# A macaron decoder layer on eight cores: loads in parts, down projections by column halves, mixer projections by halves, and folding, precasting and the last output projection placed elsewhere

**Profiler page.** How to read it: one execution, slowest core, us unless ns; L and a number is a source line. 1 busy time by engine, 2 the same in 40 slices (tenths; PEclk the granted TensorE clock), 3 DMA queues, 4 the chain that set the end, 5 groups by cost and what they waited for, 6 DMA issues and landing times.

```text
span 2399.1 us, 34357 instructions; the slowest of 8 cores (2377.8 to 2399.1 us)
## 1 busy us (share of the span) xinstructions
PE 2260.5 (94%) x11345; PEld 1125.0 (47%) x11504; DVE 1339.7 (56%) x1807; ACT 605.2 (25%) x1079; POOL 177.0 (7%) x273
## 2 busy tenths in 40 slices
PE   4899988989897999999999999999999999989997
PEld 2566653444444666444444444444444444434443
DVE  2222556757646888652256889753245788652213
ACT  3201341212541113341132102341133111441012
POOL 1121100100010120300010000200000000000001
PEclk9999999999999999999999999999999999999999
DMA  8799673632346795722271222442222112241222
GB/s 126 111 158 219 116 131 69 129 102 71 123 75 136 138 213 125 190 97 80 66 229 63 82 75 71 131 155 71 75 71 71 60 60 84 54 140 60 86 73 73
DMA packets 146456, 255.48 MB, mean 106 GB/s; under 512 B 22384, under 2 KB 93424, under 8 KB 146288
## 3 DMA queue, kind: packets, MB, share of 16 engines
q0 software_dynamic: 96464, 93.71, 22.8%
q1 hardware_dynamic: 49824, 159.57, 20.6%
HBM read 233.54 MB, written 65.08 MB: 124 GB/s over the span
## 4 chain that ended last, share of the span: by engine, by line
PE 90%; DMA 3%; DVE 2%; issue 2%; ACT 2%; SPq 0%; POOL 0%; ACTq 0%; DVEq 0%; POOLq 0%
PE bank L678 87%; PE bank L726 2%; DVE hT L895 1%; DMA wr<-ffn_w_up 1%; DMA wr<-w_in 1%; PE bank L734 1%; DMA wfold<-lnT 1%; DMA posb<-pos 0%; ACT sq L771 0%; ACT L783 0%; ACT rst L783 0%; ACT diag L826 0%; DVE lnT L1022 0%; SPq L1110 0%; DVE x L935 0%
## 5 line engine op out<-in xcount | busy, mean ns | idle before, releaser
L678 PE MATMUL bank<-hT,wr 128*128 128x512 bf16 (+1 forms) x7102 | 1419.5, 360 | 75.1 <-DVE hT L895 43.2
L678 PEld LDWEIGHTS bank<-hT,wr 128*128 128x128 bf16 x7200 | 705.8, 98 | 784.6 <-issue 95.9
L678 PE MATMUL bank<-actT,wr 128*128 128x512 bf16 (+1 forms) x3128 | 617.9, 357 | 4.9 <-ACT lnT L846 2.7
L915 DVE TENSOR_TENSOR actT<-bank,tmpf 128x512 bf16<-128x512 f32 (+1 forms) x396 | 251.4, 635 | 581.6 <-PE bank L678 535.2
L998 DVE SCALAR_TENSOR_TENSOR cacc<-ub,wh,cacc 128x1024 f32<-128x1024 bf16 (+1 forms) x424 | 530.3, 1281 | 0.0
L798 ACT ACTIVATE tmpf<-bank 128x512 f32<-128x512 f32 (+1 forms) x396 | 217.9, 551 | 1200.6 <-PE bank L678 1198.6
L678 PEld LDWEIGHTS bank<-actT,wr 128*128 128x128 bf16 x3168 | 308.3, 97 | 308.8 <-issue 5.5
L935 DVE SCALAR_TENSOR_TENSOR x<-bank,x 128x512 f32<-128x512 f32 (+1 forms) x288 | 182.1, 633 | 250.6 <-PE bank L678 246.4
L771 ACT ACTIVATE sq<-x 128x512 bf16<-128x512 f32 (+1 forms) x288 | 152.5, 575 | 135.4 <-DVE x L935 112.9
L895 DVE SCALAR_TENSOR_TENSOR hT<-x,vecs_sb,rst 128x512 bf16<-128x512 f32 (+1 forms) x216 | 138.4, 689 | 15.7 <-ACT rst L786 15.7
L1100 POOL DMA_DIRECT2D outT<-x x72 | 38.7, 542 | 1159.6 <-DVE x L904 1157.4
(11 more groups left out here) (63 smaller groups left out, 606.7 us busy)
## 6 DMA issues: line engine op xcount, KB each, us to landing
wr<-wc_ffn_g SPq DMA_DIRECT2D x56, 512.0 KB, 3.8
wr<-wc_ffn_u SPq DMA_DIRECT2D x56, 512.0 KB, 4.5
wr<-wc_ffn_d SPq DMA_DIRECT2D x48, 512.0 KB, 3.7
x<-xT POOLq DMA_DIRECT2D x48, 256.0 KB, 17.2
outT<-x POOLq DMA_DIRECT2D x48, 256.0 KB, 4.6
wr<-ffn_w_gate POOLq DMA_DIRECT2D x23, 512.0 KB, 13.5
wr<-ffn_w_up POOLq DMA_DIRECT2D x23, 512.0 KB, 14.5
wc_ffn_g<-wr SPq DMA_DIRECT2D x20, 512.0 KB, 6.8
```

What stands on the lines that cost most here:

```text
L678: ins = pe.matmul(bank(u)[:, 0:n], lhsT=l, rhs=r, start=(i == 0), stop=(i == len(pairs) - 1))
L915: dve.tensor_tensor(out=actT[:, a["fl"], sl], in0=bank(a["u2"])[:, 0:n], in1=tmpf[a["t"] % NTMP][:, 0:n], op=ALU.mult).then_inc(s_ac, mark ...
```

**Starting point.**

| what | before |
|---|---|
| fastest run | 2404.67 us |
| profiled execution | 2400.64 us |
| its span, slowest core (0) | 2399.1 us |
| spans of the eight cores | 2377.8 to 2399.1 us |
| TensorE busy | 2260.5 us (94%) |
| VectorE busy | 1339.7 us (56%) |
| ScalarE busy | 605.2 us (25%) |
| mean granted TensorE clock, core 0 | 0.978 |
| the constant posb | asked for at 8.09 us, there 9.37 us later; the first square starts at 18.88 us |
| VectorE busy in 1800 to 2100 us | 219.16 of 300 us |
| TensorE's waits on lnT in all | 8.7 us |
| moved by DMA | 255.48 MB |

**Computes.**

```python
def _swiglu(h, w_gate, w_up, w_down):
    return (jax.nn.silu(h @ w_gate) * (h @ w_up)) @ w_down

x = x + 0.5 * _swiglu(_rmsnorm(x, ffn1_norm), ffn1_w_gate, ffn1_w_up, ffn1_w_down)
h = _rmsnorm(x, mix_norm)
proj = h @ w_in                                   # [1024, 1536]: a | g | p, 512 each
u = a * jax.nn.sigmoid(g)
u = _causal_depthwise_conv(u, conv_dw, conv_dw_b) # width 31
u = jax.nn.silu(_layernorm(u, conv_ln_g, conv_ln_b))
conv_out = u @ conv_pw
pool_out = _multiscale_pool(p, pool_w, pool_scale)  # trailing means over 2, 4, 8, 16
x = x + jnp.concatenate([conv_out, pool_out], axis=-1) @ w_out
x = x + 0.5 * _swiglu(_rmsnorm(x, ffn2_norm), ffn2_w_gate, ffn2_w_up, ffn2_w_down)
y = _rmsnorm(x, final_norm)
```

**Modification.** Start: the constants are asked for on ScalarE's queue instead of SyncE's behind x; x comes in four parts a piece, each with its own semaphore; the first gate and up weights are split in other groups and asked for behind other pieces of x; the first norm's function is loaded ahead on a one-column tile. A matmul of the first group on a new hT waits for its chunk of hT alone. Down projections of the second half run column half by column half over all pieces, the squares of the first half put off behind those of the second; only FFN2 of the last tile keeps the old order. The mixer projection does chunks 0, 1 of all pieces and then 2, 3, with the convolution started between. Diagonals are made earlier, and tile 3 has 11 taps on TensorE instead of 8. The 16 fold products stand one behind each of the up steps of FFN1 of tile 1, through four stage buffers instead of two. Four weight tiles of FFN2 are cast from DRAM to DRAM in FFN1 of tile 1. The output projection of tile 3 stands between the two column halves of FFN2's second half of tile 2. The last tile's stores are issued by SyncE. The normal queue lets three background items in per step instead of two.

```diff
-X_FIRST = {4: 0, 6: 1}
+X_FIRST = {2: 0, 4: 1, 6: 2}
+PRECAST = (0, 2)
...
-NTAP = 8
-PE_TAPS = (NTAP, 0, 0, NTAP)
+NTAP = 11
+PE_TAPS = (8, 0, 0, NTAP)
...
-        first = copy is not None and key not in self.wkeys
+        cast_before = name[:4] == "ffn2" and copy is not None and copy[1:] in [(0, g) for g in PRECAST]
+        first = copy is not None and key not in self.wkeys and not cast_before
...
+    def diags(self, j, pair):
+        for c in pair:
+            self.let_in(Step("diag", j, 0, {"c": c}))
...
+        taps = {pair: [Step("conv", j, 0, {"c": c, "t": t}) for t in range(t0, CONV_W) for c in pair]
+                for pair in ((0, 1), (2, 3))}
+        if t0:
+            self.fill += [Step("pconv", j, s, {"c": c}) for c in (0, 1) for s in subs(j)]
+            self.fill += taps[0, 1][:12] + [Step("diag", j, 0, {"c": c}) for c in (2, 3)]
+            self.fill += taps[0, 1][12:-6] + [Step("pconv", j, s, {"c": c}) for c in (2, 3) for s in subs(j)]
+            self.fill += taps[0, 1][-6:] + taps[2, 3]
+        else:
+            self.fill += taps[0, 1] + taps[2, 3]
...
-            self.squares(after, j, s, dc)
+            if behind and dc >= behind:
+                self.squares(after, j, s, dc - behind)
+            if dc >= behind:
+                self.squares(after, j, s, dc)
...
+    def beginning(self):
+
+        a = [self.gu("ffn1", 0, g, 1, False) for g in (0, 1)]
+        b = [self.gu("ffn1", 0, 2, 1, False)]
+        self.ups("ffn1", 0, 0, a, (0,))
+        self.ups("ffn1", 0, 0, a, (1,))
+        self.ups("ffn1", 0, 0, b, (0, 1))
+        self.ups("ffn1", 0, 0, a + b, (2,))
+        for g in (3, 5, 7, 9):
+            self.ups("ffn1", 0, 0, [self.gu("ffn1", 0, g, 2, g > 3)])
...
+            groups = ((0, 2), (2, 1), (3, 2), (5, 2), (7, 2), (9, 2)) if f == "ffn1" else \
+                ((0, 2), (2, 2), (4, 2), (6, 2), (8, 2), (10, 1))
+            self.ups(f, j, 0, [self.gu(f, 0, g, n) for g, n in groups[:2]])
+            between = self.folds() if (f, j) == ("ffn1", 1) else None
+            for i, (g, n) in enumerate(groups[2:]):
+                tl = [self.gu(f, 0, g, n)]
+                if between is not None:
+                    self.fold_weights(i)
+                self.ups(f, j, 0, tl, None, between)
...
+        if (f, j) == ("ffn1", 1):
+            for g in PRECAST:
+                for part in "gu":
+                    self.add("precast", 0, 0, g=g, part=part)
...
-        w = [self.dn(f, 1, 0), self.dn(f, 1, 1)]
-        for s in subs(j):
-            for dg in range(2):
+        if (f, j) == ("ffn2", NTILE - 1):
+            w = [self.dn(f, 1, 0), self.dn(f, 1, 1)]
+            for s in subs(j):
+                for dc in range(KC):
+                    self.down(f, j, s, 1, w[dc // 4], dc, dc % 4)
+            return
+        for dg in range(2):
+            if dg == 1 and amid is not None:
+                amid()
+            w = self.dn(f, 1, dg)
+            for s in subs(j):
                 for dl in range(4):
-                    self.down(f, j, s, 1, w[dg], dg * 4 + dl, dl)
-
-    def fold(self, dg):
-        fc = self.weight("foldT", 0, 4, 0, 512)
-        oc = self.weight("w_out", 0, 4, dg * 512, 512)
-        fp = self.weight("foldT", 512, 1, 0, 512)
-        op = self.weight("w_out", 512, 4, dg * 512, 512)
-        self.add("fscale", 0, 0, w=fp)
-        for k in range(KC):
-            ft, wo = (fc, oc) if k < CC else (fp, op)
-            self.add("fold", 0, 0, dg=dg, k=k, ft=ft, wo=wo, u=self.use())
+                    self.down(f, j, s, 1, w, dg * 4 + dl, dl, 4)
...
+    def fold_weights(self, i):
+
+        k0, dg = 4 * (i // 2), i % 2
+        self.fold_w = (self.weight("foldT", 128 * k0, 4 if k0 == 0 else 1, 0, 512),
+                       self.weight("w_out", 128 * k0, 4, dg * 512, 512))
+        if k0:
+            self.add("fscale", 0, 0, w=self.fold_w[0])
+
+    def folds(self):
+        def fold(i, k):
+            dg = i % 2
+            ft, wo = self.fold_w
+            self.add("fold", 0, 0, dg=dg, k=4 * (i // 2) + k, no=4 * i + k, ft=ft, wo=wo, u=self.use())
             self.wuse[ft] = self.wuse[wo] = len(self.steps) - 1
+        return [lambda i=i, k=k: fold(i, k) for i in range(4) for k in range(4)]
...
+        w = (wa, wg, wp)
+        self.pins(j, 0, w)
+        self.glus(j, 0, (0, 1), w)
+        self.glus(j, 1, (0, 1), w)
+        self.pins(j, 1, w)
+        if len(WIDTHS[j]) == 3:
+            self.glus(j, 2, (0, 1), w)
+            self.start_conv(j)
+            self.glus(j, 0, (2, 3), w)
+            self.pins(j, 2, w)
+            self.glus(j, 1, (2, 3), w)
...
+        def first_middle():
+            for s in subs(1):
+                add("xload", 1, s)
+            self.diags(0, (0, 1))
+
+        self.ffn("ffn1", 0, first_middle)
...
-        self.ffn("ffn1", 3)
+        self.ffn("ffn1", 3, lambda: self.diags(3, (0, 1)))
         self.outp(2)
         self.proj(3)
-        self.ffn2(2)
-        self.outp(3)
+        self.ffn2(2, lambda: self.outp(3))
...
+        def group(u, n, pairs, *names, h=None):
             bank_free(u)
             for i, (l, r) in enumerate(pairs):
+                if h is not None and h not in h_seen:
+                    pe.wait_ge(s_h, at("h", (*h, i)))
                 ins = pe.matmul(bank(u)[:, 0:n], lhsT=l, rhs=r, start=(i == 0), stop=(i == len(pairs) - 1))
             ins.then_inc(s_mm, mark("mm", u, *names))
+            h_seen.add(h)
...
+        act.dma_start(out=vecs[:], in_=vecs_d).then_inc(s_const, 16)
+        act.dma_start(out=posb[:], in_=pos_d).then_inc(s_const, 16)
         act.wait_ge(s_setup, at("setup", "eps"))
-        act.wait_ge(s_const, 32)
+        act.activation(out=warm[:], in_=epsc[:, 0:1], func=AF.Ln)
...
+                if a["f"] == "ffn1" and j == 0:
+                    act.wait_ge(s_x0[s][c * NX0 // KC], 16)
...
-                i = a["dg"] * KC + a["k"]
+                i = a["no"]
                 act.wait_ge(s_mm, at("mm", a["u"]))
-                if i >= 2:
-                    act.wait_ge(s_wf[i % 2], 16 * (i // 2))
-                act.activation(out=stage[i % 2], in_=bank(a["u"])[:], func=AF.Copy
+                if i >= 4:
+                    act.wait_ge(s_wf[i % 4], 16 * (i // 4))
+                act.activation(out=stage[i % 4], in_=bank(a["u"])[:], func=AF.Copy
                                ).then_inc(s_fo, mark("fo", a["u"], ("stage", i)))
...
-                    pool.wait_ge(s_x0[X_FIRST[w]], 16 * KC)
+                    pool.wait_ge(s_x0[X_FIRST[w]][NX0 - 1], 16)
...
+            elif k == "precast":
+                name = "ffn2_" + a["part"]
+                c0 = a["g"] * 128
+                pool.dma_start(out=copy_d[(name, 0, a["g"])],
+                               in_=W[name][:, c0:c0 + 256].rearrange("(k p) c -> p k c", p=128)).then_inc(s_pre, 16)
...
+        x0 = xT_d.rearrange("(k p) t -> p k t", p=128)
         for s in subs(0):
             c0, n = cols(0, s)
-            for c in range(KC):
-                sp.dma_start(out=xb[0][:, c, c0:c0 + n], in_=xT_d[c * 128:(c + 1) * 128, c0:c0 + n]
-                             ).then_inc(s_x0[s], 16)
-            if s == 0:
-                sp.dma_start(out=vecs[:], in_=vecs_d).then_inc(s_const, 16)
-                sp.dma_start(out=posb[:], in_=pos_d).then_inc(s_const, 16)
+            for c in range(0, KC, KC // NX0):
+                sp.dma_start(out=xb[0][:, c:c + KC // NX0, c0:c0 + n], in_=x0[:, c:c + KC // NX0, c0:c0 + n]
+                             ).then_inc(s_x0[s][c * NX0 // KC], 16)
...
+                if it.copy not in first_at:
+                    sp.wait_ge(s_pre, 16 * len(PRECAST) * 2)
...
+        for s in subs(NTILE - 1):
+            c0, n = cols(NTILE - 1, s)
+            for c in range(KC):
+                sp.wait_ge(s_fin, at("fin", (NTILE - 1, s, c)))
+                sp.dma_start(out=outT_d[c * 128:(c + 1) * 128, TILE_0[-1] + c0:TILE_0[-1] + c0 + n],
+                             in_=x_at("fin", NTILE - 1)[:, c, c0:c0 + n]).then_inc(s_last, 16)
```

More of the change, by code:

```diff
@@ L116, in __init__ @@
         self.passed = set()
-        self.norms = Queue(2)
+        self.norms = Queue(3)
         self.lns = Queue(2)
@@ L294, in up, with down @@
         self.pe(16, n, dve_us(n))
-    def down(self, f, j, s, half, w, dc, dl):
+    def down(self, f, j, s, half, w, dc, dl, behind=0):
         n = cols(j, s)[1]
@@ L317, in dn, with ups @@
                 for z in range(3)]
-    def ups(self, f, j, half, tl, which=None):
+    def ups(self, f, j, half, tl, which=None, between=None):
         for s in subs(j) if which is None else which:
@@ L323, in ups, with ffn @@
                     self.up(f, j, s, half, wg, wu, fi, g0 + fi)
-    def ffn(self, f, j, middle=None, late=None):
-        if f == "ffn1" and j == 0:
[L327 to L332, removed]
-        else:
[L334 to L339, removed]
+                    if between:
+                        between.pop(0)()
+    def beginning(self):
```

(55 more changed lines are left out.)

56 lines of the change are left out of this document (25 added, 31 removed).

**Outcome.** New time over old: 0.9739, so faster.

| what | before | after |
|---|---|---|
| all runs of it, us | 2396.1 and 2404.67 | 2337.92 to 2340.94 (four) |
| ratio after/before | | 0.9739, 95% interval 0.9714 to 0.9764 |
| span of the profiled run, slowest core (0) | 2399.1 us | 2336.4 us |
| spans of the eight cores | 2377.8 to 2399.1 us | 2331.2 to 2336.4 us |
| TensorE busy, core 0 | 2260.5 us | 2262.2 us |

The chip has a slower state, seen as a die with a lower granted clock; two more runs of before fell in it (2771.93 and 2796.13 us) and are left out here, and where only some cores of an experiment are free of it (undisturbed), those are used and named. The kernel became 2.6% faster. The forecast of 2348 us was 10 us too high.

The account below looks back on a forecast made before the run. TensorE was taken as the bound, busy 2260.5 of 2399.1 us, leaving only its 139 us idle and clock loss around the gaps to win. Terms summed to 61 us, taken as 56, giving 2348 us, range 2320 to 2376 us.

Parts of the forecast that it names:

- The last output projection amid FFN2: Last tile's output projection put amid FFN2: removes 4.27 and 8.7 us of idle at a clock of 0.84, 15 us won.
- The first weights of FFN2 cast ahead: FFN2's first weights, loaded from float32, hold TensorE for 9.67 us; casting them ahead wins 11 us.
- The start: Kernel start: constants off x's queue and x in parts start the first square some 8 us earlier; 40 to 80 us gives 4 more.
- w_in and the diagonals: First use of both, waits of 5.3 and 6.8 us: halves free weight slots earlier, diagonals are made ahead, 10 us won.
- Folding: Fold products: 8.7 us of waits on lnT, 6.04 us of them at 509 us, and a slower clock behind; 12 us won.
- The stores on another queue: End of the kernel: issuing stores on another queue wins 2 us.
- The three added taps: Last tile: three more taps on TensorE, 24 matmuls of 512 columns, add about 5 us.
- the release of products by chunks of hT: Matmuls released by each chunk of hT win about 4 us.
- The strongest way to the other side: Column halves and earlier output projection make TensorE wait for weights or convolution: about 30 us given back, 2375 us; within 2% 0.33.

**Why the prediction was right and wrong.**

The forecast was 2348 us: a sum of parts that came to 61 us, taken as 56 us off the 2404.67 us of the kernel before. Measured were 2337.92 to 2340.94 us. That TensorE's idle time and the clock around it were all there was to win is right: on cores with a whole trace TensorE's time not busy fell from 114.4 to 123.7 us to 72.4 to 74.2 us, and its busy time by some 5 us. The total came near by luck, for the largest part of the gain was in no term and two of the larger terms, 15 and 11 us, went to parts of the change that won little or nothing. The step that failed is the pricing of waits by what TensorE waited for last, without asking what had held that back.

**The main cause, missing from the sum.** The forecast had no term for the queue of norm work, which lets three items in behind a step of TensorE instead of two, and gave no reason for leaving it out. That number alone in the kernel before gave 28.2 us (2363.63 against 2391.78 us on one chip); put back alone in the kernel after it cost 28 us (2366.2 to 2366.7 us). It is the largest single part, nearly half of the gain. Squares, statistics and hT (the normalized x) of a piece were in arrears in a queue that empties by two items a step, and TensorE waited for hT: 43.2 us in all before, 20.7 us with three items and nothing else changed, 21.4 us after, on core 0. At the last FFN of before ScalarE stood idle for 11.37 us and then did the squares two at a time, each pair behind a step of TensorE of 3.5 us, though the last of x was ready at 2135.7 us; TensorE idled 8.65 us for them.

**The last output projection amid FFN2, 15 us: a wrong attribution.** The waits were read rightly (from the last mixer projection to the last FFN's down products the kernel won 18.0 us) and the cure was not: with the projection put back behind FFN2 the kernel took 2340.58 us, 2.7 us more than its fastest run and within its spread. Only with two norm items a step is the place worth 15.5 us (2381.71 against 2366.18 us). Two parts of the change remove the same waits, and the forecast counted only the visible one.

**The first weights of FFN2 cast ahead, 11 us: wrong.** From the start of output projection 0 to the first products of FFN2 the kernel won 14.4 us (103.7 us became 89.3), but without the casts it took 2338.36 us, the same. With the mixer projections piece by piece instead of by halves the stretch took 105.5 us with the casts in place, 8.07 us of it a wait for a bf16 copy that needs no conversion. So the halves won it, and they gave it back elsewhere: without them the cores at their usual clock took 2324.2 to 2334.4 us, median 2330.0, with them 2330.8 to 2339.4 us, median 2335.5.

**The start, 12 us: 3.9 measured.** The early squares came true, even better than the 8 us said: the first square started at 6.18 us instead of 18.88, and TensorE's first product on hT at 18.28 us instead of 28.24. But x in parts, asked for without the constants between, ran ahead of the first weights, and TensorE waited 4.94 and 2.70 us for them; the clock in 40 to 80 us was still 0.78 and 0.88. With x's second and third piece held back until the first up weights were there, both waits vanished, those weights took 7.3 us from issue to landing instead of 17.5, and the kernel took 2328.08 us. The traces show the DMA engines full at that time (in the first two stretches of 20 us their busy share is given as 0.94 and 1.25 after the change). The Trainium skill states in "DMA: Bandwidth & Descriptors", section "Issuing engines are not separate DMA queues", that transfers started by different engines run on the same 16 DMA engines and interleave; the experiment agrees, since holding back transfers of one queue sped up those of another.

**w_in and the diagonals, 10 us: the waits are gone, the cause is open.** TensorE had waited 5.3 us for w_in, the weights of the mixer projection, and 6.8 us for the diagonals. The halves of the mixer projection, to which the forecast gave the weights' coming in time, are not the cause: without them no wait for w_in came back, and with the down projections piece by piece again, which cost 4 to 8 us (2342.34 to 2345.95 us), only one of 0.5 us on one core. Which part removed those 5.3 us stays open. The diagonals were not tried alone.

**Folding, 12 us: right in the kernel after, doubtful against the kernel before.** The fold products in two blocks again cost about 8 us (median of the cores at their usual clock 2344.0 against 2335.5 us). But the forecast was read from core 0 of before, whose waits for the stage buffers (8.7 us) were longer than on two other cores looked at (4.6 and 5.8 us). The stretch with all folding took 143.5 us on that core and 129.2 to 134.2 us on the other seven, against 133.4 to 135.0 us after.

**The small terms.** The stores on another queue were to give 2 us: from the start of the last down products to the end the eight cores took 55.5 to 57.7 us before and 53.8 to 57.0 us after, so 1 or 2 us at most. The three added taps were priced at 5 us from 63 products in 15.46 us, which makes 5.9 us for 24; neither they nor the release of products by chunks of hT (4 us) were isolated. The strongest way to the other side, a convolution too late or weights too late, did not happen: between mixer projection 3 and the last FFN TensorE had one wait over 0.6 us, 1.99 us for hT.

The parts do not add up to the whole: undone one by one they cost 28 us (three norm items a step), about 8 (fold products spread), 4 to 8 (down projections by column halves), at most 2.7 (place of the output projection), nothing (casts), and the halves of the mixer projection lost some 5 us. Waits that two parts remove show up in neither, as the output projection shows.

**What to carry to other kernels.**

A wait in a trace says when, not why: ask of the releaser what it itself waited for. Here ScalarE stood idle with its data ready, and only the order in which the program let its background work in held it; such a constant is tried first, as it costs nothing. Where two edits reach for the same wait, price them together, and when one is undone and nothing is lost, undo the other beside it before calling it useless. At the start, ask for transfers in the order in which they are needed, over all queues. Before a sum is read from one core, look at the others: here the slowest core had lost some 10 us in one stretch that no other core had lost.

**What the runs showed of the hardware.**

A train of short waits cost about as much again in clock: with two norm items a step instead of three the slowest core had 13.8 us more idle time and 15.0 us more busy time for the same 11528 products. Where it waited most, 19 products of 347 columns took 6.27 us at a granted clock of 0.52, 0.33 us each, while eight in a row took 1.35 us, 0.17 each.

The time recorded for a single product is not its price. In the kernel after, products of 347 columns that started at 39.61, 40.10 and 40.59 us, 0.18 us of idle between them, are recorded with 0.31 us at a granted clock of 1.00, and so are two that started at 600.90 and 601.04 us, 0.14 us apart. The price is read from start to start: 0.49 us with such a wait, 0.14 to 0.17 us in a row.
